# Bias parts formed on VectorE, no pieces of a second expert loaded ahead, and the tail's gate weights resident from the start

**Profile.** The page is one execution under the profiler, slowest core; times in us unless marked ns, Lnnn a source line. Parts: engine busy times, 40 slices in busy tenths (PEclk is TensorE's granted clock), DMA queues, the critical chain, the costliest instruction groups (busy, mean ns, idle before and its releaser), DMA issues.

```text
span 1377.2 us, 15632 instructions
## 1 busy us (share of the span) xinstructions
PE 1207.5 (88%) x5919; PEld 496.2 (36%) x5919; DVE 296.5 (22%) x844; ACT 189.0 (14%) x419; POOL 87.9 (6%) x148
## 2 busy tenths in 40 slices
PE   5999979489999899988898988889998889998866
PEld 4565664243333333332233332233333223333322
DVE  2343450142211111111111111111111111111153
ACT  2232441210100010000001000001000000100122
POOL 6000100400000000000000000000000000000000
PEclk9999987789999999999999999999999999999978
DMA  9460158059999999999999999999999999999941
GB/s 294 172 168 16 51 186 312 5 245 371 396 429 427 428 430 429 428 429 429 428 429 429 429 428 428 428 428 429 429 428 427 430 429 429 428 427 428 369 150 39
DMA packets 64555, 478.88 MB, mean 348 GB/s; under 512 B 9136, under 2 KB 26136, under 8 KB 38100
## 3 DMA queue, kind: packets, MB, share of 16 engines
q1 hardware_dynamic: 57968, 462.19, 81.1%
q0 software_dynamic: 4496, 16.02, 3.2%
q10 hardware_dynamic: 2068, 0.37, 0.2%
HBM read 469.32 MB, written 14.47 MB: 351 GB/s over the span
## 4 chain that ended last, share of the span: by engine, by line
DMA 58%; PE 35%; DVE 2%; POOL 1%; ACT 1%; issue 1%; SPq 1%; ACTq 0%; POOLq 0%; DVEq 0%
DMA ring<-in_w_up 54%; PE ps L762 33%; DMA area<-in_b_down 2%; POOL area L531 1%; DMA ring<-expert_rows 1%; PE ps L774 1%; DMA X<-in_x_sample 0%; DMA expert_rows<-area,rowi 0%; DVE X L1437 0%; DMA out_dk_s<-ring 0%; PE ps L1016 0%; PE ps L871 0%; PE ps L873 0%; SPq L374 0%; SPq L411 0%
## 5 line engine op out<-in xcount | busy, mean ns | idle before, releaser
L762 PE MATMUL ps<-ring,area 128*64 128x512 f32 x3232 | 728.0, 597 | 93.3 <-DMA ring<-in_w_up 76.8
L762 PEld LDWEIGHTS ps<-ring,area 128*64 128x64 f32 x3232 | 221.8, 137 | 556.2 <-issue 383.8
L1381 DVE TENSOR_SCALAR area<-ps 128x512 f32<-128x512 f32 x34 | 23.5, 691 | 429.4 <-PE ps L762 429.4
L762 PE MATMUL ps<-ring,hT 128*128 128x512 f32 (+2 forms) x320 | 110.9, 570 | 2.8 <-issue 2.3
L762 PE MATMUL ps<-H,area 128*64 128x512 f32 (+1 forms) x420 | 103.1, 609 | 2.5 <-DVE area L1355 2.5
L558 POOL DMA_INDIRECT expert_rows<-area,rowi x34 | 33.2, 977 | 979.7 <-ACT area L715 979.7
L762 PE MATMUL ps<-area 128*64 128x1 f32 (+6 forms) x756 | 79.0, 285 | 1.7 <-issue 1.2
L1385 DVE TENSOR_SCALAR area<-ps 128x512 f32<-128x512 f32 x34 | 23.5, 692 | 259.5 <-PE ps L762 259.5
L762 PE MATMUL ps<-hT,ring 128*128 128x320 f32 x256 | 74.9, 448 | 0.0
L704 ACT ACTIVATE area<-ps 128x512 f32<-128x512 f32 x35 | 20.9, 597 | 393.4 <-PE ps L762 393.4
L762 PEld LDWEIGHTS ps<-ring,hT 128*128 128x128 f32 (+1 forms) x320 | 46.9, 176 | 61.7 <-issue 58.8
(11 more groups left out here) (193 smaller groups left out, 556.0 us busy)
## 6 DMA issues: line engine op xcount, KB each, us to landing
ring<-in_w_up SPq DMA_DIRECT2D x68, 2048.0 KB, 25.8
ring<-in_w_down SPq DMA_DIRECT2D x68, 2048.0 KB, 22.6
ring<-in_w_gate SPq DMA_DIRECT2D x66, 2048.0 KB, 25.2
ring<-in_w_in SPq DMA_DIRECT2D x16, 512.0 KB, 8.4
ring<-in_w_in SPq DMA_DIRECT2D x2, 2048.0 KB, 9.6
ring<-in_w_o SPq DMA_DIRECT2D x2, 2048.0 KB, 15.1
early<-in_w_gate SPq DMA_DIRECT2D x2, 2048.0 KB, 19.0
ring<-in_w_ple_gate SPq DMA_DIRECT2D x1, 4096.0 KB, 31.6
```

Source lines behind the costliest of these rows:

```text
L762: return T.matmul(out, lhsT, rhs, start=first, stop=last)
L1381: V.tensor_scalar(gate, ps[:, G_BANK, :], LIMIT, None, ALU.min).then_inc(g_sb, 1)
```

**Timings so far.**

| what | before |
|---|---|
| median of 3 runs | 1383.2 us (1380.15 to 1385.09) |
| the profiled execution: its time, its span | 1379.01 us, 1377.2 us |
| PE busy | 1207.5 us (88%) |
| DVE busy | 296.5 us (22%) |
| ACT busy | 189.0 us (14%) |
| POOL busy | 87.9 us (6%) |
| HBM read, written | 469.32 MB, 14.47 MB |
| DMA in nearly every slice from the 12th to the 36th of 40 | 427 to 431 GB/s |
| chain that ended last | DMA 58%, PE 35%, DVE 2% |
| PE ps L762, idle before, most of it by `DMA ring<-in_w_up` | 93.3 us, 76.8 us |
| DVE L1383 TENSOR_TENSOR 128x512 f32, one | 693 ns |

**Task.**

```python
def _moe(h, w_r, b_r, w_gate, b_gate, w_up, b_up, w_down, b_down):
    ...
    logits = (hf @ w_r + b_r).astype(jnp.float32)
    top_v, top_i = lax.top_k(logits, TOP_K)          # 4 of 32
    ...
    def expert(acc, xs):
        wg, bg, wu, bu, wd, bd, c = xs
        g = jnp.minimum(hf @ wg + bg, SWIGLU_LIMIT)
        u = jnp.clip(hf @ wu + bu, -SWIGLU_LIMIT, SWIGLU_LIMIT)
        y = ((u + 1.0) * (g * jax.nn.sigmoid(SWIGLU_ALPHA * g))) @ wd + bd
        return acc + c[:, None].astype(y.dtype) * y, None
...
    x = x + _moe(_rmsnorm(x, g_ffn), ...)
    x = x + (p_i @ w_ple_proj) * jax.nn.sigmoid(_rmsnorm(x, g_ple) @ w_ple_gate)
...
y_prompt = _rmsnorm(xp, g_final)                      # and y_sample
```

**Patch.** The nine bias loads are issued when the new key rows are in PSUM, ahead of the first expert pieces. The five steps that make the bfloat16 parts move from ScalarE and GpSimd to VectorE, between the copies of the key rows and the first residual add. GpSimd's subtractions go, which stood ahead of its index constants. Pieces 0 and 1 of the second item are loaded like all others, into the ring when the first item has used them. `early` takes the tail's gate weights behind pieces 3 and 4 of the first item, and the small operands of the tail go into slots 2 and 3 when the last item has used them.

```diff
-        wple = ring[:, 0:2, :]...
-        late = early[:, :, :].rearrange("p b n -> p (b n)")
-        ple = late[:, 0:NT * D]...
+        wple = early[:, :, :]...
+        ple = ring[:, 0, 0:NT * D]...
+        wproj = ring[:, 2, 0:2048]...
+        prow = ring[:, 3, 0:768]...
...
+            sp.wait_ge(kr_ps, 8)
+            for r, nm in enumerate(("b_gate", "b_up", "b_down")):
+                for k in range(3):
+                    sp.dma_start(bias32[k * NE:(k + 1) * NE, r * D:(r + 1) * D], A[nm][0]).then_inc(bias_in, 16)
             sp.wait_ge(out_dma, OUT_PRE)
             load(0, 0)
             sp.wait_ge(mixed_ok, 1)
             sp.wait_ge(o_ps, NO)
             for s in (1, 2, 5):
                 load(0, s)
-            for r, nm in enumerate(("b_gate", "b_up", "b_down")):
-                for k in range(3):
-                    sp.dma_start(bias32[...], A[nm][0]).then_inc(bias_in, 16)
             sp.wait_ge(wo_ps, 2 * NT)
             for s in (3, 4):
                 load(0, s)
-            for s in range(2):
-                load(1, s, early, ahead)
-            for s in range(2):
-                wait_used(FIRST, s)
-                load(2, s)
-            for s in range(2, PPI):
-                wait_used(FIRST, s)
-                load(1, s)
-            with sp.Fori(1, NE - 2) as j:
-                ...
+            sp.dma_start(wple, A["w_ple_gate"][0]...).then_inc(tail_in[0], 16)
+            with sp.Fori(0, NE - 1) as j:
+                for s in range(PPI):
                     wait_used((j, 0), s)
                     load(lin((j, 1), 1), s)
...
-            sp.wait_ge(ahead[1], 16)
-            wait_used(SECOND, 1)
+            wait_used((n1, 0), 2)
+            sp.dma_start(wproj, ...).then_inc(tail_in[1], 16)
+            wait_used((n1, 0), 3)
             sp.dma_start(prow[:, 0:2, :], ...).then_inc(tail_in[2], 16)
             ...
-            sp.dma_start(wproj, ...).then_inc(tail_in[1], 16)
-            wait_used((n1, 0), 1)
-            sp.dma_start(wple, ...).then_inc(tail_in[0], 16)
...
 # GpSimd
-            for k in (2, 1):
-                pool.wait_ge(bias_part, 3 - k)
-                v = bias32[0:k * NE, :]
-                g.tensor_tensor(v, v, bparts[0:k * NE, :, :]..., ALU.subtract).then_inc(bias_rest, 1)
 # ScalarE
-            act_e.wait_ge(bias_in, 16 * 9)
-            s.activation(parts, bias32, ACT.Copy).then_inc(bias_part, 1)
-            for k in (2, 1):
-                act_e.wait_ge(bias_rest, 3 - k)
-                s.activation(parts[0:k * NE, :], bias32[0:k * NE, :], ACT.Copy).then_inc(bias_part, 1)
 # VectorE, behind new_key_rows() and ahead of the residual adds
+            dve.wait_ge(bias_in, 16 * 9)
+            link(V.tensor_copy(parts, bias32))
+            for k in (2, 1):
+                v = bias32[0:k * NE, :]
+                link(V.tensor_tensor(v, v, parts[0:k * NE, :], ALU.subtract))
+                ins = V.tensor_copy(parts[0:k * NE, :], v)
+                if k == 2:
+                    link(ins)
+            ins.then_inc(bias_part, 1)
```

More of the change, by code:

```diff
@@ L214, in build @@
         wout = [piece(3), piece(4)]
-        wple = ring[:, 0:2, :].rearrange("p b n -> p (b n)").rearrange("p (c n) -> p c n", c=DC)
-        late = early[:, :, :].rearrange("p b n -> p (b n)")
[L218 to L222, removed]
+        wple = early[:, :, :].rearrange("p b n -> p (b n)").rearrange("p (c n) -> p c n", c=DC)
+        ple = ring[:, 0, 0:NT * D].rearrange("p (t n) -> p t n", t=NT)
+        wproj = ring[:, 2, 0:2048].rearrange("p (c n) -> p c n", c=2)
+        pT = ring[:, 2, 2048:2688].rearrange("p (c n) -> p c n", c=2)
+        prow = ring[:, 3, 0:768].rearrange("p (t n) -> p t n", t=NT)
+        gfin = ring[:, 3, 768:1792]
         tsig = ring[:, 3, 1792:2816]
@@ L232, in build @@
         x_in, g_in, small_in, kc_in, vc_in, ff_in, tab_in = [sem(n) for n in ("x_in", "g_in", "small_in", "kc_in", "vc_in", "ff_in", "tab_in")]
-        bias_in, bias_part, bias_rest, rel_out, rel_rows, rel_in, out_dma = [sem(n) for n in ("bias_in", "bias_part", "bias_rest", "rel_out", "rel_rows", "rel_in", "out_dma")]
+        bias_in, bias_part, rel_out, rel_rows, rel_in, out_dma = [sem(n) for n in ("bias_in", "bias_part", "rel_out", "rel_rows", "rel_in", "out_dma")]
         wqk = [sem(f"wqk{i}") for i in range(CHUNK_SLOTS)]
@@ L255, in build @@
         wst = [sem(f"wst{i}") for i in range(RING)]
-        ahead = [sem(f"ahead{i}") for i in range(2)]
         piece_used = sem("piece_used")
@@ L335, in ple_bank @@
             return (0, 6, 0)[t]
-        FIRST, SECOND = (None, 0), (None, 1)
+        FIRST = (None, 0)
         G_BANK, U_BANK, Y_BANK, ROWS_BANK, TOK_BANK, ACT_BANK, TAB_BANK, NUM_BANK = range(8)
@@ L369, in _, with load @@
                 sp.dma_start(vcache[x], A[n].rearrange(RE[n], p=P)).then_inc(vc_in, 16)
-            def load(e, s, into=None, done=None):
+            def load(e, s):
                 src = wexp[s // 2][bass.ds(e, 1), s % 2].rearrange("a p c n -> (a p) c n") if not isinstance(e, int) else wexp[s // 2][e, s % 2]
-                sp.dma_start((ring if into is None else into)[:, s, :].rearrange("p (c n) -> p c n", c=QC), src).then_inc((done or wst)[s], 16)
+                sp.dma_start(ring[:, s, :].rearrange("p (c n) -> p c n", c=QC), src).then_inc(wst[s], 16)
             def wait_used(i, s):
@@ L408, in _ @@
                 load(0, s)
-            for r, nm in enumerate(("b_gate", "b_up", "b_down")):
-                for k in range(3):
-                    sp.dma_start(bias32[k * NE:(k + 1) * NE, r * D:(r + 1) * D], A[nm][0]).then_inc(bias_in, 16)
             sp.wait_ge(wo_ps, 2 * NT)
@@ L414, in _ @@
                 load(0, s)
-            for s in range(2):
-                load(1, s, early, ahead)
-            for s in range(2):
-                wait_used(FIRST, s)
-                load(2, s)
-            for s in range(2, PPI):
-                wait_used(FIRST, s)
-                load(1, s)
-            with sp.Fori(1, NE - 2) as j:
-                for s in range(2, PPI):
+            sp.dma_start(wple, A["w_ple_gate"][0].rearrange("(c p) n -> p c n", p=P)).then_inc(tail_in[0], 16)
+            with sp.Fori(0, NE - 1) as j:
+                for s in range(PPI):
                     wait_used((j, 0), s)
                     load(lin((j, 1), 1), s)
[L427 to L432, removed]
             sp.wait_ge(items_ok, 1)
@@ L439, in _ @@
                     load(e, s)
-            sp.wait_ge(ahead[1], 16)
-            wait_used(SECOND, 1)
+            wait_used((n1, 0), 2)
+            sp.dma_start(wproj, A["w_ple_proj"][0].rearrange("(c p) n -> p c n", p=P)).then_inc(tail_in[1], 16)
+            wait_used((n1, 0), 3)
             sp.dma_start(prow[:, 0:2, :], A["p_prompt"][0, 0].rearrange("(t p) n -> p t n", p=P)).then_inc(tail_in[2], 16)
@@ L444, in _ @@
             sp.dma_start(gfin, A["g_final"].rearrange("(a n) -> a n", a=1).to_broadcast([P, D])).then_inc(tail_in[2], 16)
-            sp.dma_start(wproj, A["w_ple_proj"][0].rearrange("(c p) n -> p c n", p=P)).then_inc(tail_in[1], 16)
-            wait_used((n1, 0), 1)
-            sp.dma_start(wple, A["w_ple_gate"][0].rearrange("(c p) n -> p c n", p=P)).then_inc(tail_in[0], 16)
             sp.wait_ge(rows_ok, 3 * NT + 2)
@@ L526, in _ @@
                 g.dma_start(O[nm + "_s"][0, 0], krow[x][0:DEC, 2, :]).then_inc(out_dma, 16)
-            for k in (2, 1):
-                pool.wait_ge(bias_part, 3 - k)
-                v = bias32[0:k * NE, :]
-                g.tensor_tensor(v, v, bparts[0:k * NE, :, :].rearrange("p r n -> p (r n)"), ALU.subtract).then_inc(bias_rest, 1)
             pool.wait_ge(o_sb, NO)
@@ L684, in _ @@
                 s.activation(hT[:, c, :], ps[:, c, 0:NTOK], ACT.Copy).then_inc(hT_sb, 1)
-            parts = bparts.rearrange("p r n -> p (r n)")
-            act_e.wait_ge(bias_in, 16 * 9)
-            s.activation(parts, bias32, ACT.Copy).then_inc(bias_part, 1)
-            for k in (2, 1):
-                act_e.wait_ge(bias_rest, 3 - k)
-                s.activation(parts[0:k * NE, :], bias32[0:k * NE, :], ACT.Copy).then_inc(bias_part, 1)
             for t in range(NT):
@@ L1029, in product @@
             def product(i, s, stat, b):
[L1031 to L1035, removed]
+                pe.wait_ge(wst[s], lin(i, 16, 16))
+                w = ring[:, s, :].rearrange("p (c n) -> p c n", c=QC)
                 for c in range(QC):
@@ L1076, in _ @@
             tokens(FIRST)
-            pe.wait_ge(bias_part, 3)
+            pe.wait_ge(bias_part, 1)
             trip(FIRST)
@@ L1080, in _ @@
             n1 = pe.value_load(cnti[0:1, 0:1], min_val=NE - 1, max_val=ITEMS - 1)
-            trip(SECOND)
-            with pe.Fori(1, n1) as j:
+            with pe.Fori(0, n1) as j:
                 trip((j, 1))
@@ L1092, in _ @@
             pe.wait_ge(tail_in[1], 16)
+            pe.wait_ge(tail_in[0], 16)
             def tile_to_T(t):
@@ L1118, in _ @@
```

(5 more changed lines are left out.)

**After the run.** Run time went down by 1.3%.

The changed kernel takes 1364.72 us (median, 1362.36 to 1367.11), the kernel before 1384.14 us on the same chip: a ratio of 0.9865, 95% interval 0.9838 to 0.9892, or 19.4 us less. The forecast was 1365 us.

What follows compares the result with a forecast made beforehand. The middle was taken as bound by DMA, so the stream's start, bytes and pauses count: -20 + 10 - 6 - 2 = -18 us, 1383 to 1365 us, range 1358 to 1373.

Steps and rivals of the forecast that it cites:

- The start: Output projection: early biases remove TensorE's 18.3 us standstill, plus about 2 us of clock; request for pieces 3 and 4 earlier: -20.
- Five passes on VectorE: Bias split in VectorE's idle stretch: two subtractions at 4.2 us, three somewhat cheaper copies, 15 us, ending near 230 us.
- The move to VectorE as part of the gain: Bias split before the projection's first add: early fetch with VectorE's five passes lets TensorE go straight on, 18.3 us saved.
- The 4 MiB of gate weights now stand in the stream ahead of experts, in the place of two pieces: Expert DMA stream: 4 MiB ahead of experts at 428 GB/s delays the experts' end by 9.8 us, +10 in the sum.
- The pauses of the second item: DMA stream near 342 and 356 us, a little near 316: pauses go when every use frees a slot, -6 us.
- The tail: End of kernel: gate weights no longer share DMA with the last scatter and the 8.04 us gather wait, -2 us.

Runs made afterwards that it cites:

- The layout alone: Kernel before with no second-item pieces loaded ahead and gate weights resident from the start, biases loaded and split as before: 1382.99 us, ratio 1.001.

**Why the prediction was right, and which of its steps missed.**

The main cause of the 19.4 us (1384.14 to 1364.72 us, ratio 0.9865, interval 0.9838 to 0.9892) is the place of nine bias loads in SyncE's DMA queue. Before, they were asked for behind four expert pieces, landed at 242.7 us, and held the three bfloat16 parts of the biases, GpSimd's constants, the projection's first residual add and so the request for the last pieces of the first item, while TensorE stood still for 18.3 us. With that block of code moved and nothing else changed the kernel took 1362.45 us, 0.9853 of the kernel before (0.9837 to 0.987).

Two things change with the place: the loads are asked for some 11 us earlier, counted from the start of the projection, and they no longer stand behind four pieces of 2 MiB. No run separates the two. By the traces the last bias landed some 26 us earlier on that scale, and most of it is the shorter time from issue to landing, 5.3 us where it was 21.2 us. The Trainium skill, DMA: Bandwidth & Descriptors, section "Queues, rings and completion order", says that each DMA engine takes the descriptors of one ring in their order. The trace agrees: the last of the four pieces landed at about 239 us, 22.0 us after it was asked for, and the last bias right behind it at 242.7 us.

- **The start, forecast at -20 us** (18 us of pause, 2 us of clock behind it). Right: 20.2 us between the start of the projection and the request for pieces 3 and 4. The pause went entirely (18.1 us), and the 2.1 us behind it are the clock: eight transposes and 16 matmuls took 1.97 + 8.26 us before and 1.04 + 7.03 us after. In the kernel before TensorE's granted clock was 0.65 over the idle 18 us and 0.75 over the next 9 us, between its levels of 1.2 and 2.4 GHz; after the change it was 1.00 over the 9 us that begin with the same transposes. One reading was off, without weight in the sum: the biases stood behind four expert pieces, not three.
- **Five passes on VectorE, forecast at 15 us in its idle stretch.** 12.1 us: the subtractions took 3.35 us each for 3,072 elements, not 4.2, because the price from 512 elements carried each instruction's fixed cost six times: float32 operations of this kind took 288 ns for 128 elements and 693 ns for 512, so by estimate some 0.15 us is fixed and 3,072 elements cost 3.4 us. It changed nothing, as VectorE had 4 us to spare. The Trainium skill, VectorE: DVE Perf Modes, section "The perf-mode tier table", has a float32 copy from SBUF at twice the rate of a two-tensor operation; the trace agrees, 1.75 us for the copy and 3.35 us for the subtraction of the same 64x3072, a factor of 1.9, here with a bfloat16 output.
- **The move to VectorE as part of the gain.** The prediction told the early loads and the new engine as one step. They are not equal. With the early loads and the steps back on ScalarE and GpSimd the kernel took 1363.26 us, the ratio of the change (0.9864): the old chain ends at 247.4 us, just before TensorE's transposes at 249.1 us. The move pays only if the loads stay late: then it took 1373.31 us, 8.3 us under the kernel before, since 12 us of VectorE stand in for 21 us of two engines and GpSimd's constants.
- **"The 4 MiB of gate weights now stand in the stream ahead of experts, in the place of two pieces": +10 us.** The size fits and the cause, read literally, was not right: this step missed. With the gate weights taken out of the front again (1365.31 us) the stream was no sooner: 978.0 us from first reload to the last up piece, as in the change (978.1) and against 974.0 before. Those weights fill a stretch of 12 us in which DMA otherwise moves almost nothing. What costs is that two expert pieces are no longer loaded in that stretch and have to be fetched later, in the part that DMA bounds, 9.9 us by estimate from the 29.7 us of a steady item of six pieces. Dropping the pieces is the cost; putting the gate weights there is free.
- **The pauses of the second item, forecast at -6 us.** They went as forecast: no kernel without pieces ahead shows dips there. Such a kernel needs 978 us from the first reload to the last up piece where one with pieces ahead needs 974. Only this net of 4 us is measured; with 9.9 us for the two pieces it leaves 5.9 us for the pauses. The pauses were the price of loading ahead into slots whose use freed nothing.
- **The tail, forecast at -2 us for scatter and gather.** Half right. The last scatter went from 5.76 to 2.28 us, and is 2.3 us in each kernel whose gate weights come early, 5.7 to 5.8 us in each whose come late. The gather did not change (8.04 and 8.15 us): in the kernel before, all but three packets of the gate weights were through when its data began to move, at 1308 us. In the profiled pair the first 16 gate matmuls gave 1.3 us back, at a lower granted clock (0.68 against 0.77), whose cause is open. That the tail still came out at -2.1 us, the figure forecast, is luck.

The sum was -18 us, the spans behind the projection's start gave -17.7 us, the medians -19.4 us. The layout alone is a wash (1382.99 us, ratio 1.001, interval 0.9998 to 1.0023): +4 us in the stream, -3.5 us in the scatter.

**What to carry to other kernels.**

A small load on which a chain of engines hangs should be asked for ahead of large ones that nobody needs yet; look at what stood before it in its queue before moving its work to a faster engine. When a stream is bound by DMA, find the stretches where it is idle: the 4 MiB moved there cost nothing here, and the pieces that left it were paid for later. Loading ahead into buffers whose use frees no slot gave back part of its gain as a pause one round later.

**What the runs showed of the hardware.**

- The last scatter, an indirect DMA issued by GpSimd that moved 0.04 MB, took 2.3 us when the DMA engines were otherwise idle and 5.7 to 5.8 us with a 4 MiB load in flight from SyncE's queue. The 5 MB gather behind it took 8.0 to 8.2 us in all kernels; in none of them did it share DMA with more than the end of that load.
- A float32 subtraction of 3,072 elements for each partition took 6.0 us on GpSimd and 3.35 us on VectorE, both for 64 and for 32 partitions.
- The 48 matmuls of the output projection took 22.5 to 23.5 us from run to run, and the profiled projections began between 223.6 and 229.7 us. A single pair of profiles can be off by 6 us for this alone; here it hid a third of the gain.
